# A state-space scan rewritten: decay on ScalarE, drive and sum on GpSimd, gating of z inside the scan

## The chip, the cores and the metric

The kernel runs on one core of a Trainium2 chip. The metric is the device time of one execution in microseconds. Lower is better. The engines are PE (matrix products), DVE (VectorE), ACT (ScalarE), POOL (GpSimd) and SP (a queue that issues DMAs).

## What is computed

One step of a two-layer decoder for 256 prompt tokens and 8 sample tokens. Layer 0 is a state-space mixer and a dense feed-forward block, layer 1 a gating mixer and a mixture of eight experts. The change lies in the mixer of layer 0. With H = 32 heads of 64 rows, 4 groups and 128 state columns it computes

```python
def ssd_recurrent(x, dt, a_neg, Bm, Cm, h0):          # the 8 samples, one token each
    upd = jnp.einsum('bgn,bgrp->bgrpn', bt, xt * dtt[..., None])
    hs = (jnp.exp(dtt * a)[..., None, None] * hs + upd).astype(jnp.float32)
    yt = jnp.einsum('bgn,bgrpn->bgrp', ct, hs)
# both paths, then:
y = y + d_skip[:, None] * xs
yg = y.reshape(b, L, D_INNER) * jax.nn.silu(z)
yg = yg.reshape(b, L, SSD_GROUPS, D_INNER // SSD_GROUPS)
yg = yg * lax.rsqrt(jnp.mean(yg * yg, axis=-1, keepdims=True) + EPS)
yg = yg.reshape(b, L, D_INNER) * gnorm_w
return yg @ w_out, new_ssm, new_conv
```

The prompt goes through the same recurrence in its chunked form (two chunks of 128 tokens, products of decay matrices). The new states of the samples, 16 blocks of 128 rows x 8 samples x 128 columns, are an output.

## The kernel before

The order on each engine is written out by hand, and semaphores tie the engines together. Tokens lie on the free axis: 264 columns are 256 prompt tokens and 8 samples. A weight tile comes in by SP, is split into two parts (`split_1`, L377, on ACT; `split_2`, L389, on DVE or POOL) and is used in three products on PE (L938 to L940). The projection fills `xbc` (16 tiles of x, four of B, four of C). Then the scan runs over 16 steps t, each two heads and one state block; four steps share a group of B and C.

In step t PE makes the log decays (`log_decay`, L1031), the products for y (L1051 to L1054) and the dense tile of z (24 products); once in four steps also the chunk states (L1071, L1076) and copies of the B and C rows over all partitions (L1084). ACT makes the exponentials (L686, L690), copies z out of PSUM (L715), splits a weight tile in odd steps, and makes for each sample b a copy of the old state times its decay into a ring `hd` of four (L725, eight per step). DVE makes `ce` and `mm_` (L1519, L1522), the four segment operations (L1508), y out of PSUM (L1495), the second half of the split, then for each sample the update of the state (L1537: B row times a scalar plus the `hd` copy) and the sum over C times the new state (L1542), and at last the samples' y (L1545), which raises `y_sample`. POOL makes three weighted products per group (`weighted`, L520), and behind `y_sample` it issues the DMA that stores a state block and the one that loads another (L543, L511; three buffers `st`).

Behind the scan come, each for all 16 tiles: Silu of z on ACT (L731), the gating on DVE (L1553), squares on ACT (L738), their sums on PE (L1095), mean, root and reciprocal by group (L742, L1343), the scaling (L1561), the first and second part of the result (L745, L1567). In the middle PE transposes the rows of the new convolution state (L1104), DVE copies them out (L1573), POOL stores them (L551, L552). Then the output projection runs over eight tiles, weight tiles 20 to 27, with the residual on DVE (L1583). The feed-forward block follows.

## Time and profile before

| | before |
|---|---|
| median of 3 runs | 1815.25 us (1813.16 to 1816.39) |
| the profiled execution, its own time | 1813.57 us |
| its span | 1811.5 us |
| busy PE / DVE / ACT / POOL | 1676.7 / 1350.5 / 1094.9 / 227.9 us |

The span is the time from the first to the last instruction of one profiled execution. The busy shares are means over stages with different limits; what a stage waits for is read from its own windows, its timeline and the chain of waits.

### The profile page before, as it was taken

The page shows a single profiled execution, that of the slowest core. Times are in us where ns is not written, and L with a number is a line of the kernel's source. Part 1 is how long each engine was busy: PE and PEld are TensorE (multiplying, and loading weights), DVE is VectorE, ACT ScalarE, POOL GpSimd, SP SyncE. Part 2 cuts the span into 40 slices and gives each one's busy share as a digit, 9 for nine tenths or more (in the row PEclk, how much of TensorE's full clock was granted, in tenths as well). Part 3 has the DMA queues.
Part 4 walks back from the last instruction along what each step waited for, and adds up shares of the span by engine and source line. Part 5 has one row for each costly group of instructions (what it writes and reads, how often), then busy time and mean ns, then how long its engine had stood idle before and what let it go on. Part 6 is the DMA issues. An engine that isn't in the chain of part 4 may idle for free.

```text
span 1811.5 us, 26186 instructions
## 1 busy us (share of the span) xinstructions
PE 1676.7 (93%) x9438; PEld 1435.7 (79%) x9438; DVE 1350.5 (75%) x1733; ACT 1094.9 (60%) x1093; POOL 227.9 (13%) x140
## 2 busy tenths in 40 slices
PE   5898884879999899979999999999999999999995
PEld 4887773869999898958888888888888888888883
DVE  5797788544444676468979878889789888888985
ACT  5555555334443463347767777677777777777774
POOL 1002211025444222300000000000000000000000
PEclk9988787989999999979999999999999999999997
DMA  6345563356647544439999999999999999999995
GB/s 180 117 144 152 165 169 96 106 162 187 172 135 205 187 150 130 144 131 374 356 362 386 352 379 372 357 385 364 349 394 353 372 379 354 377 370 351 392 356 186
DMA packets 246213, 482.38 MB, mean 266 GB/s; under 512 B 10659, under 2 KB 151203, under 8 KB 245835
## 3 DMA queue, kind: packets, MB, share of 16 engines
q1 hardware_dynamic: 233152, 448.00, 70.0%
q0 software_dynamic: 7152, 26.03, 5.3%
q10 hardware_dynamic: 5838, 7.41, 1.2%
q8 instruction: 45, 0.74, 0.2%
q14 instruction: 26, 0.21, 0.0%
HBM read 463.80 MB, written 17.80 MB: 266 GB/s over the span
## 4 chain that ended last, share of the span: by engine, by line
PE 85%; DVE 8%; ACT 3%; DMA 2%; issue 1%; DVEq 0%; SPq 0%; ACTq 0%; POOLq 0%
PE bank L1296 12%; PE bank L1298 12%; PE bank L1297 12%; PE bank L938 8%; PE bank L939 8%; PE bank L940 8%; PE bank L1318 6%; PE bank L1317 6%; PE bank L1319 6%; PE bank L1270 1%; ACT part L377 1%; DVE part L389 1%; PE bank L1084 1%; DVE arena L1405 1%; DVE rs L1343 1%
## 5 line engine op out<-in xcount | busy, mean ns | idle before, releaser
L1896 DVE TENSOR_TENSOR raw_r<-raw_w,part 128x2048 fp32r<-128x2048 f32 x336 | 759.4, 2290 | 129.9 <-ACT part L851 119.0
L851 ACT ACTIVATE part<-raw_w 128x2048 fp32r<-128x2048 f32 x336 | 636.6, 1917 | 164.6 <-DMA raw_w<-in_moe_w_gu_dram 118.3
L1296 PE MATMUL bank<-part,xh 128*128 128x512 f32 x896 | 358.3, 400 | 1.5 <-DVE xl L1851 1.5
L1298 PE MATMUL bank<-part,xl 128*128 128x512 f32 x896 | 354.3, 395 | 0.0
L1297 PE MATMUL bank<-raw_r,xh 128*128 128x512 f32 x896 | 354.3, 395 | 0.0
L938 PE MATMUL bank<-ah,part 128*128 128x264 f32 x928 | 278.5, 300 | 11.4 <-DVE al L1356 8.0
L940 PE MATMUL bank<-al,part 128*128 128x264 f32 x928 | 269.2, 290 | 0.0
L1296 PEld LDWEIGHTS bank<-part,xh 128*128 128x128 f32 x896 | 168.4, 188 | 41.3 <-issue 1.9
L1298 PEld LDWEIGHTS bank<-part,xl 128*128 128x128 f32 x896 | 168.3, 188 | 41.2
L389 DVE TENSOR_TENSOR raw_r<-raw_w,part 128x1536 fp32r<-128x1536 f32 (+2 forms) x65 | 120.7, 1859 | 106.2 <-ACT part L377 105.7
L1297 PEld LDWEIGHTS bank<-raw_r,xh 128*128 128x128 f32 x896 | 168.6, 188 | 39.2
L938 PEld LDWEIGHTS bank<-ah,part 128*128 128x128 f32 x928 | 182.2, 196 | 19.7 <-issue 17.0
L389 POOL TENSOR_TENSOR raw_r<-raw_w,part 128x512 fp32r<-128x512 f32 (+1 forms) x62 | 148.1, 2393 | 300.5 <-ACT part L377 300.5
L940 PEld LDWEIGHTS bank<-al,part 128*128 128x128 f32 x928 | 181.1, 195 | 0.0
L1317 PE MATMUL bank<-part,hEh 128*128 128x512 f32 x448 | 180.3, 402 | 0.0
L377 ACT ACTIVATE part<-raw_w 128x2048 fp32r<-128x2048 f32 (+1 forms) x93 | 167.5, 1811 | 17.6 <-PE bank L940 11.6
L1318 PE MATMUL bank<-raw_r,hEh 128*128 128x512 f32 x448 | 177.0, 395 | 0.0
L1319 PE MATMUL bank<-part,hEl 128*128 128x512 f32 x448 | 176.8, 395 | 0.0
L939 PE MATMUL bank<-ah,raw_r 128*128 128x264 f32 x608 | 174.8, 287 | 0.0
L939 PEld LDWEIGHTS bank<-ah,raw_r 128*128 128x128 f32 x608 | 117.1, 193 | 0.0
L581 POOL DMA_INDIRECT sum_d<-moe,sidx x8 | 12.7, 1586 | 719.0 <-ACT moe L887 719.0
L1319 PEld LDWEIGHTS bank<-part,hEl 128*128 128x128 f32 x448 | 84.0, 187 | 20.5
(361 smaller groups left out, 2315.5 us busy)
## 6 DMA issues: line engine op xcount, KB each, us to landing
raw_w<-in_moe_w_gu_dram SPq DMA_DIRECT2D x227, 1024.0 KB, 5.6
raw_w<-in_moe_w_down_dram SPq DMA_DIRECT2D x112, 1024.0 KB, 5.0
raw_w<-in_ffn_w_gu_dram SPq DMA_DIRECT2D x44, 512.0 KB, 5.3
raw_w<-in_ssd_w_in_dram SPq DMA_DIRECT2D x20, 1024.0 KB, 5.2
raw_w<-in_sgu_w_in_dram SPq DMA_DIRECT2D x16, 1024.0 KB, 5.6
raw_w<-in_ffn_w_down_dram SPq DMA_DIRECT2D x16, 704.0 KB, 4.9
raw_w<-in_state_ssm_dram POOLq DMA_DIRECT2D x16, 512.0 KB, 5.9
out_dram<-raw_w POOLq DMA_DIRECT2D x16, 512.0 KB, 3.9
```

Of the source, the lines that this page charges most:

```text
L389: eng.tensor_tensor(second_half(n, a, b), raw_w[:, q, a:b], first_half(n, a, b).bitcast(F32), ALU.subtract).then_inc(S("part2_pool" if poo ...
L851: act.activation(first_half(ND + n, 0, SLOT), raw_w[:, q, :], ACT.Copy).then_inc(S("part1"), 1)
L938: mm(out, w[0], x[0], start=start, stop=False)
L939: mm(out, w[1], x[0], start=False, stop=False)
L940: return mm(out, w[0], x[1], start=False, stop=stop)
L1296: mm(out, xh[:, k, :], w[0][:, kk, c], start=(k == 0), stop=False)
L1297: mm(out, xh[:, k, :], w[1][:, kk, c], start=False, stop=False)
L1298: ins = mm(out, xl[:, k, :], w[0][:, kk, c], start=False, stop=(k == DT - 1))
L1317: mm(out, hEh[:, kf, :], w[0][:, kk, c], start=(kf == 0), stop=False)
L1318: mm(out, hEh[:, kf, :], w[1][:, kk, c], start=False, stop=False)
L1319: ins = mm(out, hEl[:, kf, :], w[0][:, kk, c], start=False, stop=(kf == ET - 1))
L1896: tt(second_half(ND + n, 0, SLOT), raw_w[:, q, :], first_half(ND + n, 0, SLOT).bitcast(F32), ALU.subtract).then_inc(S("part2"), 1)
```

## The change

The samples' y no longer needs the new state. It is written as decay times (C times the old state) plus drive times (C times B); the second term is prepared once ahead of the scan (`cb`, `cbd`, a product on PE). The sums over C times the state (now L1635) stand ahead of the update.

The update is taken apart. ACT multiplies the state block by its decay in place, eight instructions per step (L741), behind `y_sample` of that step. POOL forms the drive, 128x1024, B rows times `dtx` (L574), and adds it to the decayed block (L577), which raises `h_new`. The B and C rows reach all partitions by DMA from a scratch tensor in memory (`spread`, L553), C in two buffers, B in one (`sbb`), which is refilled behind the last sum of a group. The products of L1084 are gone. The state blocks are loaded and stored by SP, between its weight tiles 17 to 24.

The mask of the decays goes into the log decays on PE as a large negative number, and the subtraction into the bias of four exponentials on ACT (L735) instead of the four segment operations on DVE. z is gated inside the scan: ACT takes a tanh (L753), DVE forms z (L1585) and gates it one step behind (L1592), ACT squares it two steps behind (L721), PE sums the squares. The norm of groups 0 and 1 is finished in steps 10 to 15; groups 2 and 3 follow behind the scan. The first two output tiles start with the first eight inputs (`out_first`), and the rows of the convolution state are transposed between the later output tiles.

ACT, one step of the scan of before, from z's copy to the next (L686 and L690 are the exponentials, L725 the decay copies):

```order
L715 ACTIVATE arena<-bank 128x264
L725 ACTIVATE sq<-raw_w,arena 128x128 x8
L686 ACTIVATE arena<-bank 128x256
L690 ACTIVATE arena<-arena 128x512
L715 ACTIVATE arena<-bank 128x264
L377 ACTIVATE part<-raw_w 128x2048
L725 ACTIVATE sq<-raw_w,arena 128x128 x8
```

The same stretch now (L730 and L735 the exponentials, L741 the decay in place, L753 the tanh, L721 the square):

```order
L730 ACTIVATE arena<-bank 128x256
L735 ACTIVATE arena<-bank,arena 128x128 x4
L741 ACTIVATE raw_w<-raw_w,arena 128x128 x8
L753 ACTIVATE arena<-bank 128x264
L721 ACTIVATE sq<-arena 128x264
L730 ACTIVATE arena<-bank 128x256
L735 ACTIVATE arena<-bank,arena 128x128 x4
L741 ACTIVATE raw_w<-raw_w,arena 128x128 x8
```

The decay stands behind the exponentials of the next step and ahead of the tanh of its own; the copy of z is gone and a square has come in.

POOL, the first steps of the scan of before (L520 the weighted products, L543 and L511 the state transfers):

```order
L520 TENSOR_TENSOR scratch<-raw_w,arena 128x512 x6
L543 DMA out_dram<-raw_w 128x8x128
L511 DMA raw_w<-in_state_ssm_dram 128x8x128
L543 DMA out_dram<-raw_w 128x8x128
L511 DMA raw_w<-in_state_ssm_dram 128x8x128
L543 DMA out_dram<-raw_w 128x8x128
L511 DMA raw_w<-in_state_ssm_dram 128x8x128
L543 DMA out_dram<-raw_w 128x8x128
L511 DMA raw_w<-in_state_ssm_dram 128x8x128
L520 TENSOR_TENSOR scratch<-raw_w,arena 128x512 x3
```

And now (L553 the spreads, L545 the weighted products, L574 the drive, L577 the sum):

```order
L553 DMA raw_w<-bc_d 128x8x128
L574 TENSOR_TENSOR arena<-raw_w,arena 128x1024
L577 TENSOR_TENSOR raw_w<-raw_w,arena 128x1024
L574 TENSOR_TENSOR arena<-raw_w,arena 128x1024
L577 TENSOR_TENSOR raw_w<-raw_w,arena 128x1024
L545 TENSOR_TENSOR scratch<-raw_w,arena 128x512 x3
L574 TENSOR_TENSOR arena<-raw_w,arena 128x1024
L577 TENSOR_TENSOR raw_w<-raw_w,arena 128x1024
L574 TENSOR_TENSOR arena<-raw_w,arena 128x1024
L577 TENSOR_TENSOR raw_w<-raw_w,arena 128x1024
L553 DMA raw_w<-bc_d 128x8x128 x2
```

The state transfers have left the queue; a drive and a sum stand in each step, and the weighted products of the next group between two sums.

DVE, the end of a step and the start of the next, before (L1545 raises `y_sample`, L1537 the updates):

```order
L1545 SCALAR_TENSOR_TENSOR arena<-arena,small 128x8
L1519 TENSOR_TENSOR arena<-arena 128x256
L1522 TENSOR_TENSOR arena<-arena,raw_w 128x512
L1508 TENSOR_SCALAR arena<-bank,arena 128x128 x4
L1495 SCALAR_TENSOR_TENSOR arena<-arena,small,bank 128x256
L389 TENSOR_TENSOR part<-raw_w,part 128x2048
L1537 SCALAR_TENSOR_TENSOR raw_w<-raw_w,arena,sq 128x128 x8
L1542 ISA arena<-raw_w 128x128
```

And now, from the last products with C of a step on (L1641 and L1642 raise `y_sample`):

```order
L1635 ISA arena<-raw_w 128x128
L1635 ISA arena 128x1
L1592 TENSOR_TENSOR arena<-arena 128x264
L1641 TENSOR_TENSOR arena<-arena 128x8
L1642 TENSOR_TENSOR arena<-arena 128x8
L399 TENSOR_TENSOR part<-raw_w,part 128x2048
L1619 TENSOR_TENSOR arena<-arena 128x256
L1624 TENSOR_TENSOR arena<-arena,raw_w 128x512
L1585 SCALAR_TENSOR_TENSOR arena<-arena,bank 128x264
L1575 SCALAR_TENSOR_TENSOR arena<-arena,small,bank 128x256
L1635 ISA arena<-raw_w 128x128
```

The updates are gone, the products with C come right behind z and y, and the gating stands ahead of the operations that raise `y_sample`.

The core of the diff, cut to what the text speaks of:

SP, state blocks between the weight tiles:

```diff
+                if 17 <= n < 25:
+                    states(2 * n - 34)
+                    states(2 * n - 33)
```

POOL, the loop of the scan:

```diff
             for t in range(IT):
...
-                pool.wait_ge(S("y_sample"), t + 1)
-                pool.dma_start(h_out[t], st[:, t % SB]).then_inc(S(f"so{t % SB}"), 16)
...
+                if t % 4 == 2 and g + 1 < G:
+                    weighted(g + 1)
+                pool.wait_ge(S(f"st{t % SB}"), 16 * (t // SB + 1))
+                pool.wait_ge(S("sbb_in"), 16 * (g + 1))
+                pool.wait_ge(S("y_sample"), max(t, 1))
+                own.did(pool.tensor_tensor(drive[g // 3], sbb, dtx[:, t, :].unsqueeze(2).to_broadcast((P, NS, P)), ALU.mult))
+                pool.wait_ge(S("decayed"), t + 1)
+                own.settle()
+                own.did(pool.tensor_tensor(st[:, t % SB], st[:, t % SB], drive[g // 3], ALU.add))
+                own.settle()
+                pool.nop().then_inc(S("h_new"), 1)
+                if t % 4 == 3 and g + 1 < G:
+                    spread(sbb, 0, g + 1, "sbb_in")
```

ACT, the same loop:

```diff
-                    act.activation(zT[:, t, :], psum[(CT + t) % 2][:, 0:T], ACT.Copy).then_inc(S("z_ready"), 1)
...
+                            act.activation(ex[t % 2][:, 2 * h + c, :], psum[2 + t % 2][:, 256 * h + P * c:256 * h + P * c + P],
+                                           ACT.Exp, bias=nla[:, c, 2 * t + h:2 * t + h + 1]).then_inc(S("ex_ready"), 1)
+                if t:
...
+                    act.wait_ge(S("y_sample"), t)
                     for b in range(NS):
-                        n = NS * t + b
-                        if n >= HB:
-                            act.wait_ge(S("upd"), n - HB + 1)
-                        act.activation(hd[:, n % HB, :], st[:, t % SB, b, :], ACT.Copy,
-                                       scale=sexp[:, t, 1, b:b + 1]).then_inc(S("decayed"), 1)
+                        ins = act.activation(st[:, (t - 1) % SB, b, :], st[:, (t - 1) % SB, b, :], ACT.Copy,
+                                             scale=sexp[:, t - 1, 1, b:b + 1])
+                    ins.then_inc(S("decayed"), 1)
...
+                    act.activation(th, psum[(CT + t - 1) % 2][:, 0:T], ACT.Tanh, scale=0.5).then_inc(S("th_ready"), 1)
...
+                if t >= 2:
+                    square(t - 2)
                 if t % 2 == 1 and t < IT - 1:
...
+                if t == 10:
+                    act.wait_ge(S("gms_ready"), 1)
+                    act.activation(rs[:, :, :], rs[:, :, :], ACT.Sqrt).then_inc(S("groot_ready"), 1)
+                if 11 <= t < 15:
+                    first_parts(2 * t - 22, 2 * t - 20)
```

PE, the first two output tiles:

```diff
+                for m in range(2):
+                    both[m] = weight(20 + m)
+                    for k in range(8):
+                        pe.wait_ge(S("yg2"), k + 1)
```

DVE, the loop of the scan and the end of the output projection:

```diff
+                if t:
+                    z_out(t - 1)
+                    y_out(t - 1)
+                if t < IT:
+                    if t % 4 == 0:
+                        dve.wait_ge(S(f"sbc{g % 2}"), 16 * (g // 2 + 1))
+                    dve.wait_ge(S(f"st{t % SB}"), 16 * (t // SB + 1))
+                    for b in range(NS):
+                        own.settle(1)
+                        own.did(dve.tensor_tensor_reduce(junk[:, b % 2], st[:, t % SB, b, :], sbc[:, g % 2, b, :], 1.0, 0.0,
+                                                         ALU.mult, ALU.add, ys[:, b:b + 1]))
                 if t:
...
+                    gated(t - 1)
+                if t < IT:
+                    own.settle()
+                    step(tt(ys, ys, sexp[:, t, 1, :], ALU.mult))
+                    own.did(tt(xbc[:, t, NP_:T], xbc[:, t, NP_:T], ys, ALU.add))
+                    own.settle()
+                    dve.nop().then_inc(S("y_sample"), 1)
                 if t % 2 == 1 and t < IT - 1:
                     split_2(dve, 15 + t // 2)
...
-                    stt(out=st[:, t % SB, b, :], in0=sbc[:, 0, b, :], scalar=dtx[:, t, b:b + 1], in1=hd[:, n % HB, :],
-                        op0=ALU.mult, op1=ALU.add).then_inc(S("upd"), 1)
...
+                if t == 11:
+                    dve.wait_ge(S("groot_ready"), 1)
+                    own.did(dve.reciprocal(rs[:, :, :], rs[:, :, :]))
+                if 11 <= t < 15:
+                    scaled(2 * t - 22)
+                    scaled(2 * t - 21)
...
+            conv_out(5)
+            dve.wait_ge(S("conv_out"), 80)
             norm(1, IT)
```

## Rows read from the trace of the kernel before

**Rows 1.** Stages: start:end, length, busy us of PE, PEld, DVE, ACT, POOL, then clock.
```profile
100.00:128.00 28.00, 24.84 (x198) 23.52 (x196) 25.87 (x58) 16.24 (x23) 0.59 (x1) 0.96 0.52 165
...
150.00:200.00 50.00, 41.20 (x266) 35.63 (x264) 40.02 (x162) 28.08 (x69) 11.49 (x13) 0.83 0.60 170
...
304.00:340.00 36.00, 22.73 (x129) 18.75 (x130) 26.18 (x47) 12.88 (x29) 1.08 (x2) 0.86 0.02 4
```
**Rows 2.** Chain of waits, scan and tail: start us, length us, engine, tile, line.
```profile
127.87 3.78 PE bank L1031 x8
...
139.38 4.13 PE bank L1084 x32
...
153.68 2.29 DVE part L389
...
307.18 2.84 PE bank L1104 x12
```
**Rows 3.** Line L1545 as a whole, and the second output tile on DVE.
```profile
L1545 DVE SCALAR_TENSOR_TENSOR arena<-arena,small x16: 227/227/228, 148.9 to 290.2; 128x8 f32<-128x8 f32 x16
...
340.15 0.43 DVE L1583 TENSOR_TENSOR xT<-xT,bank 128x264 f32<-128x264 f32 x1 [0.79 <-PE bank L940]
```
**Rows 4.** Timelines of GpSimd and of DVE, two splits, 399 to 408 us.
```profile
399.65 1.29 POOL L389 TENSOR_TENSOR raw_r<-raw_w,part 128x512 fp32r<-128x512 f32 x1 [12.83 <-ACT part L377]
403.16 2.87 POOL L389 TENSOR_TENSOR raw_r<-raw_w,part 128x512 fp32r<-128x512 f32 x1 [2.23 <-ACT part L377]
...
399.68 2.87 DVE L389 TENSOR_TENSOR raw_r<-raw_w,part 128x1536 fp32r<-128x1536 f32 x1 [2.52 <-ACT part L377]
...
403.12 1.76 DVE L389 TENSOR_TENSOR raw_r<-raw_w,part 128x1536 fp32r<-128x1536 f32 x1 [0.23 <-ACT part L377]
```
**Rows 5.** GpSimd's weighted products beside the updates: min, median, max ns; one timeline row.
```profile
L520 POOL TENSOR_TENSOR scratch<-raw_w,arena x12: 1038/1044/1083, 127.4 to 222.4; 128x512 f32<-128x512 f32 x12
...
220.44 3.04 POOL L520 TENSOR_TENSOR scratch<-raw_w,arena 128x512 f32<-128x512 f32 x3
...
L1537 DVE SCALAR_TENSOR_TENSOR raw_w<-raw_w,arena,sq x8: 337/338/970, 222.7 to 225.1; 128x128 f32<-128x128 f32 x8
```
**Rows 6.** Timeline of ACT and DVE in the scan and behind it.
```profile
285.56 2.43 ACT L725 ACTIVATE sq<-raw_w,arena 128x128 f32<-128x128 f32 x8
...
301.24 1.28 ACT L742 ACT_TABLE_LOAD   x1
...
225.40 0.28 DVE L1542 CUSTOM_DVE_ANT_0 arena<-raw_w 128x128 f32<-128x128 f32 x1
...
227.27 0.23 DVE L1545 SCALAR_TENSOR_TENSOR arena<-arena,small 128x8 f32<-128x8 f32 x1
227.73 0.43 DVE L1519 TENSOR_TENSOR arena<-arena 128x256 f32<-128x256 f32 x1 [0.23 <-DVE arena L1545]
```
**Rows 7.** Groups by form, 127 to 392 us: count, busy us, mean ns, idle before.
```profile
L1095 PE MATMUL bank<-sq,ones 128*128 128x264 f32 x32 | 12.4, 548 | 13.4 <-ACT sq L738 13.2
...
L1343 DVE RECIPROCAL rs<-rs 128x264 f32<-128x264 f32 x5 | 9.0, 1803 | 6.7 <-ACT rs L742 6.2 <-ACT rs L632 0.5
...
L1561 DVE SCALAR_TENSOR_TENSOR arena<-arena,V,rs 128x264 f32<-128x264 f32 x16 | 6.8, 488 | 0.1
...
L745 ACT ACTIVATE zh<-arena 128x264 fp32r<-128x264 f32 x16 | 6.5, 423 | 9.6 <-DVE arena L1561 9.6
...
L1553 DVE TENSOR_TENSOR arena<-arena 128x264 f32<-128x264 f32 x16 | 5.6, 430 | 0.0
...
L1573 DVE COPY raw_w<-bank 11x512 f32<-11x512 f32 x6 | 3.9, 675 | 1.0 <-PE bank L1104 1.0
```
**Rows 8.** DMA: GpSimd issuing state loads; landing times of two kinds.
```profile
L511 POOL DMA_DIRECT2D raw_w<-in_state_ssm_dram x14 | 12.4, 887 | 0.3 <-issue 0.3
...
raw_w<-in_state_ssm_dram POOLq DMA_DIRECT2D x16, 512.0 KB, 5.9
...
out_dram<-raw_w POOLq DMA_DIRECT2D x1, 36.0 KB, 2.0
```

More of the change, by code:

```diff
@@ L552, in _ @@
-            pool.dma_start(o[5][0, :, 2, :], ncv[3:11, :]).then_inc(S("conv_out"), 16)
-            for n in range(23, SSD_TILES):
-                split_2(pool, n, True)
-            for k in range(SB):
-                pool.wait_ge(S(f"so{k}"), 16 * len(range(k, IT, SB)))
-            pool.wait_ge(S("conv_out"), 48)
-            pool.wait_ge(S("fin_out"), 16 * G)
+                g = t // 4
+                if t % 4 == 0 and g + 1 < G:
+                    if g:
+                        pool.wait_ge(S("y_sample"), 4 * g)
+                    spread(sbc[:, (g + 1) % 2], 1, g + 1, f"sbc{(g + 1) % 2}")
@@ L599, in _ @@
             for k, row in enumerate(("ssd_dt_bias", "ssd_a_log", "ssd_d")):
-                act.dma_start(hrow[k:k + 1, :], i[row]).then_inc(S("v_in"), 16)
+                for w in range(2):
+                    act.dma_start(hrow[k:k + 1, H * w:H * w + H], i[row]).then_inc(S("v_in"), 16)
             act.wait_ge(S("pool_own"), 4)
@@ L677, in _, with first_parts, square @@
             fin_out = o[2][0, 0].rearrange("(g t w) q n -> g (w q) t n", g=G, w=2)
-            misc = 4
             split_1(act, 14)
+            def first_parts(a, b):
+                for n in range(a, b):
+                    act.wait_ge(S("yg_ready"), n + 1)
+                    act.activation(zh[:, n, :], zT[:, n, :], ACT.Copy).then_inc(S("yg1"), 1)
+            def square(n):
+                act.wait_ge(S("gated"), n + 1)
+                if n >= 2:
+                    act.wait_ge(S("sq_used"), n - 1)
+                act.activation(sq[:, n % 2, :], zT[:, n, :], ACT.Square).then_inc(S("sq_ready"), 1)
@@ L727, in _ @@
[L727 to L745 removed]
+                    act.wait_ge(S("la"), t + 1)
@@ new lines, in out_first @@
+            def out_first():
+                pe.wait_ge(S("z_ready"), IT)
+                both = [None, None]
+                for m in range(2):
+                    both[m] = weight(20 + m)
+                    for k in range(8):
+                        pe.wait_ge(S("yg2"), k + 1)
+                        product(psum[m][:, 0:T], [u[:, k, :] for u in both[m]], (zh[:, k, :], zl[:, k, :]), k == 0, False)
+                    if m == 0:
+                        group_square(IT - 1)
+                for k in range(8, IT):
+                    pe.wait_ge(S("yg2"), k + 1)
+                    for m in range(2):
+                        ins = product(psum[m][:, 0:T], [u[:, k, :] for u in both[m]], (zh[:, k, :], zl[:, k, :]), False, k == IT - 1)
+                        if k == IT - 1:
+                            ins.then_inc(S("o_mm"), 1)
@@ L1114, in out_proj @@
                         pe.wait_ge(S("x_ready"), xbase + m - 1)
-                    for c in range(per):
+                    for c in range(per if n > 1 or m >= 2 else 0):
                         w = weight(n0 + per * m + c)
@@ new lines, in y_out, with z_out, gated @@
+                own.settle()
+                dve.nop().then_inc(S("y_done"), 1)
+            def z_out(u):
+                dve.wait_ge(S("th_ready"), u + 1)
+                if u == 12:
+                    dve.wait_ge(S("h_new"), 12)
+                stt(out=zT[:, u, :], in0=th, scalar=1.0, in1=psum[(CT + u) % 2][:, 0:T],
+                    op0=ALU.add, op1=ALU.mult).then_inc(S("z_ready"), 1)
+            def gated(u):
+                dve.wait_ge(S("z_ready"), u + 1)
+                dve.wait_ge(S("y_done"), u + 1)
+                tt(zT[:, u, :], zT[:, u, :], xbc[:, u, :], ALU.mult).then_inc(S("gated"), 1)
@@ L1539, in _ @@
-                for b in range(NS):
-                    dve.wait_ge(S("upd"), NS * t + b + 1)
-                    own.settle(1)
-                    own.did(dve.tensor_tensor_reduce(junk[:, b % 2], st[:, t % SB, b, :], sbc[:, 1, b, :], 1.0, 0.0,
-                                                     ALU.mult, ALU.add, ys[:, b:b + 1]))
-                own.settle()
-                step(stt(out=xbc[:, t, NP_:T], in0=xbc[:, t, NP_:T], scalar=dcol[:, t:t + 1], in1=ys,
-                         op0=ALU.mult, op1=ALU.add))
@@ new lines, in _, with conv_out @@
+            dve.nop().then_inc(S("ssd_over"), 1)
+            mean_square(2)
+            mean_square(3)
+            dve.wait_ge(S("groot_ready"), 2)
+            for g in (2, 3):
+                own.did(dve.reciprocal(rs[:, g % 2, :], rs[:, g % 2, :]))
+                for n in range(4 * g, 4 * g + 4):
+                    scaled(n)
+                for n in range(4 * g, 4 * g + 4):
+                    second_part_z(n)
+            split_2(dve, 22)
+            def conv_out(q):
+                dve.wait_ge(S("misc"), 4 + 2 * G + q + 1)
+                a, b = divmod(q, 4)
+                dve.tensor_copy(ncv[a][:, 512 * b:512 * b + 512], psum[5 + q % 2][0:11, :]).then_inc(S("misc_free"), 1)
+                if q in (3, 5):
+                    dve.wait_ge(S("misc_free"), 4 + 2 * G + q + 1)
```

445 lines of the change are left out of this document (225 added, 220 removed).

## The prediction

> **What bounds the kernel now.** I read the stage table first [rows 1]. The scan (about 128 to 290 us) and the tail behind it are the only stretches that the change rewrites; everything from the second output tile on is bound as before and moves as one block. In the scan no engine is full: of 50 us PE shows 41, DVE 40, ACT 28, POOL 11. So a chain through several engines sets the pace, and the chain of waits names its links [rows 2]: a split of a weight tile (ACT, then 2.29 us on DVE), the update of the states on DVE behind the decay copies of ACT, and once in four steps PE's broadcast of B and C (4.13 us). The first `y_sample` (L1545) stands at 148.9, the last at 290.2 [rows 3]: 15 steps in 141.3, or 9.4 each, with 21 us for the first, counted from the chain's 127.87 [rows 2]. From 290.4 it takes until 340.15 to have the second output tile [rows 3]; there PE shows 22.7 of 36 us and almost no DMA [rows 1], since Silu, gating, squares, roots and splits run one behind the other.
>
> **What the change takes away.** Per step DVE loses eight updates (8 x 0.34 = 2.7 us [rows 5]), the four segment operations, and the wait for them; per group PE loses the broadcast. The first step then has no 4.13 us broadcast and no update ahead of its products: I put it at 9 us instead of 21. Behind the scan the four Silu, the sixteen gatings and half of the normalisation are gone. DVE's own work per step is ce 0.43 [rows 6], mm of twice that width, z and y of the gating's 0.43 each [rows 7], the eight products with C, gating, two small operations and half a split of 2.29, some 7 us. If DVE alone set the pace the scan would be 112 us.
>
> **What takes its place.** The products with C now read the old state, but the decay writes it in place, so the decay of step t waits for `y_sample(t)`; GpSimd's sum waits for the decay; and GpSimd's drive of the next step stands behind that sum in its queue. Neither waits for the next step's products with C, but they share something with DVE. Where a GpSimd and a DVE operation with two SBUF inputs meet, one stands still until the other is through [rows 4]: at 399.65 GpSimd's split took its 1.29 us and DVE's took 2.87 instead of 1.76; at 403.12 DVE came first with 1.76 and GpSimd took 2.87 instead of 1.29. In the scan itself, of eight updates of 0.34 us one took 0.97: it was held while the third weighted product ran [rows 5]. So I charge GpSimd's time to the chain from one `y_sample` to the next:
> - eight decay copies on ACT, 2.43 us for eight [rows 6];
> - GpSimd's sum over 128x1024. No row has that size. Twice the weighted product of 128x512 (1.04 us [rows 5]) is 2.1, twice the split's share of 128x512 (1.29 [rows 4]) 2.6; both inputs are dense as in the split, the output is plain as in the product, so I take 2.3;
> - GpSimd's drive for the next step, with a broadcast operand as in the weighted product: 2.1 (to 2.6). DVE's first product slips in between the two, the other seven come behind;
> - the eight products with C, 1.87 us from the first to the operation behind them [rows 6];
> - gating, 0.43 [rows 7], and two small operations, each 0.46 from start to the next start [rows 6]: 0.92.
> Sum 2.43 + 2.3 + 2.1 + 1.87 + 0.43 + 0.92 = 10.05, against 9.4 before. That is the heart of the forecast: the redesign frees DVE but puts 4.4 us of GpSimd on the path, while 2.7 us of updates left it.
>
> The Trainium skill, "GPSIMD Engine Reference", section "Performance versus the Vector engine", gives 4497 ns for an addition of 2048 fp32 per partition on GpSimd; half, 2.25 us, is an estimate for 1024, and with it for both operations the sum below would be 1.6 us longer.
>
> **The scan's sum.** Sixteen links of 10.05 are 161; the first step has no GpSimd ahead of it, -1. Added to the path:
> - the three later calls of `weighted`, 3.04 us each [rows 5], stand between two sums of GpSimd, +9 (before they ran beside PE);
> - the B operand of the drive has one buffer, re-spread by a DMA issued behind the last sum of a group. A state transfer of the same 512 KB lands in 5.9 us, with 0.9 us for the issue about 7 [rows 8]; the chain covers some 4.5 of it until the next sum, so 3 x 2.3 = +7;
> - odd steps: a split of 2.29 us [rows 2] now also wants the port, ahead of the sum; the decay hides most, +3;
> - steps 10 to 15 also carry the first half of the normalisation: root with one table load to it and one back, 1.28 each [rows 6] and about 0.8; a double reciprocal, 2 x 1.80; eight scalings of 0.49 and eight second parts of the gating's form, 0.43, on DVE, eight first parts of 0.42 on ACT ahead of the decay [rows 7]: 3.4 + 3.6 + 3.9 + 3.4 + 3.4 = 17.7, +1 for the two means;
> - the last decay, z, gating: +5.
> In all 161 - 1 + 9 + 7 + 3 + 18.7 + 5 = 202.7 us. Ahead of it B's and C's product on 8 partitions: three DVE operations, two near the 0.67 of a copy of 11x512 [rows 7] and one near 0.23, with their waits 1.9, in a stage where DVE is busy 25.9 of 28 us [rows 1].
>
> **The tail.** Groups 2 and 3: square 0.42 (a first part's form), sum of squares 0.55 [rows 7], two means 0.9, table load and roots 2.1, then twice a reciprocal 1.80 with four scalings and four second parts (1.95 + 1.72), last products 1.3: 16.2. Both first tiles have had eight of sixteen products by then, so second tile ends 127.87 + 1.9 + 202.7 + 16.2 = 348.7, +8.5 on 340.15. Then the split of tile 22 stands behind the last second part and was hidden before: +1.5. The conv rows leave the gap they filled: twelve transposes 2.84 us [rows 2], queued closely perhaps 0.45 for four, six times, +2.7 on PE; the last copy (0.67 [rows 7]), two DMA issues (at most 0.9 each) and a landing (2.0) [rows 8] now stand ahead of the next norm, of which 1.3 us of PE work hides a part: I take +3.7. Sum +16.4.
>
> Costed at nothing: state transfers on SP's queue, where loads of weight tiles 17 to 24 stand behind waits for `h_new`. Tile 17+k waits for the state of step 2k+1 and is split at step 5+2k, three steps or 30 us later against a load of 5 us; if that cover went, PE would wait for weights. The four exponentials per step on ACT come ahead of the decay and end while DVE works; ACT has 7 of 10 us to do. The reordered constants at the start lie beside loads.
>
> **Time.** The profiled execution took 1813.6 us, 1.7 below the median of the runs. 1813.6 + 16.4 = 1830.0; beside the median 1831.7. I say 1831.
>
> **The rivals.**
> A, DVE's products with C don't lose the port. They are custom operations, and no row shows one beside a GpSimd tensor operation. Then seven products (1.6 to 1.87 us) run under sum and drive in each step that GpSimd sets, some 13 of 16: -23 us, 1808, faster by 0.4%. For it: the missing row. Against: they read two SBUF tensors as the updates do, and those were held [rows 5]. It decides from the point where 9 trains are free (16.4 / 1.87). The Trainium skill, "SBUF — State Buffer", section "Who interferes with whom", says that a DVE instruction with two SBUF inputs contends with a GpSimd instruction that reads SBUF, and that the one that starts first keeps the pair for its whole length. By that rule the products are held and A falls; rows 4 agree for subtraction.
> B, GpSimd is hidden altogether: its work lies under the split and the waits, and the step is decay 2.43, tanh 0.42 (a first part's form), z and y 0.9, products 1.87, gating and the small ones 1.35, or 7.0 us. Then the scan is some 48 us shorter, 1783. Against it stand rows 4 and 5.
> C, GpSimd's long operations cost more than in proportion, or the spread lands late. At 3.0 us each, 16 x 1.6 = +26, or landing at 12 us, 3 x 6 = +18: 1849 to 1857. For it: nothing of that size is in the trace; against: 128x512 is even, 1.04 to 1.08 over twelve [rows 5].
> D, errors of the sum cancel it: saved gaps of the tail are larger than I counted, within 0.2% of before.
> PE's clock is in the range, not a case. In the scan the granted clock is 0.83 [rows 1]; longer steps leave PE idle longer, and if all its work ran at 1.2 GHz, dense tile and y would push some steps, about +7.
>
> **How the numbers follow.** Forecast (+8 to +30 us) 0.58, A 0.16, B 0.07, C 0.12, D 0.07. A and B are faster by over 0.2%, D is within it, forecast and C slower; 0.2% (3.6 us) is about what a measurement of this kernel can tell from no change. A part of A falls short of 0.2%, a part of the forecast comes out ahead: faster 0.23, same 0.08, slower 0.69. Bounds: GpSimd at 2.1 for both is -3, at 2.6 for both +13, the clock +7; downward the range takes in A. So 1803 to 1849, leaving out B and most of C.
>
> **What would show it.** Right: `y_sample` to `y_sample` about 10 us in quiet steps and 13 to 14 in the steps with `weighted`, products with C standing (or beginning) only when GpSimd's operations end, steps 11 to 15 at 13 to 16, first gating of the last step near 330. Wrong: a train of products that runs evenly inside a GpSimd operation (A); steps near 7 us (B); GpSimd rows over 2.8 us, or the drive ending idle time on a DMA of more than 4 us (C). If the scan is 16 x 10 but the total is the same, the tail was sized wrongly.

## The result and the profile after

The changed kernel takes 1835.28 us (median of four runs, 1830.94 to 1835.65) against 1814.20 us before: 1.0112 times, with a 95% interval of 1.0090 to 1.0135. That is slower, by 21 us where I had said 16, and 1835 lies in the range. The profiled execution of after is the quickest of its four runs, 1830.94 us; its own distance to the profiled one of before is 17.4 us, and the account below is for that pair (0.9 us of its sum is made up later).

| stretch (profiled executions) | before | after | difference | forecast |
|---|---|---|---|---|
| to the first operation behind the projection (DVE) | 127.7 | 136.3 | +8.6 | +1.9 |
| first step, to the first `y_sample` | 21.2 | 6.5 | -14.7 | -12 |
| fifteen steps, `y_sample` to `y_sample` | 141.3 | 183.7 | +42.4 | +47.4 |
| last `y_sample` to the third output tile's start | 50.0 | 25.0 | -25.0 | -27.3 |
| from there to the next norm's reciprocal | 48.7 | 55.7 | +7.0 | +6.4 |
| sum | | | +18.3 | +16.4 |

The stages of after, as in [rows 1] (start:end, length, then busy us of PE, PEld, DVE, ACT, POOL, the granted clock, DMA share, GB/s):

```profile
100.00:128.00 28.00, 23.27 (x181) 23.09 (x180) 20.69 (x48) 13.73 (x19) 3.90 (x4) 0.94 0.80 188
...
150.00:200.00 50.00, 40.70 (x255) 34.00 (x253) 40.49 (x119) 29.42 (x85) 22.91 (x14) 0.83 0.65 147
...
250.00:300.00 50.00, 25.39 (x149) 20.28 (x149) 30.47 (x99) 21.34 (x55) 14.63 (x10) 0.73 0.57 128
300.00:335.00 35.00, 20.58 (x116) 17.61 (x117) 25.18 (x61) 14.83 (x46) 17.15 (x8) 0.71 0.45 129
```

GpSimd's 11.5 us of 50 have become 22.9. Between 250 and 335 us no engine is even at three quarters: PE shows 25.4 of 50 us there, and the granted clock of the two windows is 0.73 and 0.71 (before, the window from 250 to 300 us has PE at 34.2 and the clock at 0.76). In the stage ahead of the scan DVE, 25.9 of 28 us before, is down to 20.7, and the DMA engines stand at 0.80 where they stood at 0.52.

`y_sample` is raised behind line L1642 now, the counterpart of [rows 3]; here the line as a whole, and what the long operations cost (by form, 127 to 405 us: busy us, mean ns, idle before):

```profile
L1642 DVE TENSOR_TENSOR arena<-arena x16: 166/168/168, 142.8 to 326.5; 128x8 f32<-128x8 f32 x16
```

```profile
L1635 DVE CUSTOM_DVE_ANT_0 arena<-raw_w 128x128 f32<-128x128 f32 x128 | 49.8, 449 | 23.3 <-DMA raw_w<-in_state_ssm_dram 20.0 <-DVE arena L1575 3.3
...
L577 POOL TENSOR_TENSOR raw_w<-raw_w,arena 128x1024 f32<-128x1024 f32 x12 | 28.7, 2391 | 51.5 <-ACT raw_w L741 50.9
...
L574 POOL TENSOR_TENSOR arena<-raw_w,arena 128x1024 f32<-128x1024 f32 x12 | 23.4, 1949 | 59.0 <-DVEq L1644 36.5 <-issue 20.7 <-POOL raw_w L577 1.6
```

GpSimd's sum takes 2.39 us and its drive 1.95, where I had taken 2.3 and 2.1. (The Trainium skill's "GPSIMD Engine Reference", section "Performance versus the Vector engine", had led to an estimate of 2.25 for each. Their sum is 4.34 against 4.5.) The products with C (L1635) average 449 ns where the same operation took 289 before:

```profile
L1542 DVE CUSTOM_DVE_ANT_0 arena<-raw_w 128x128 f32<-128x128 f32 x128 | 29.4, 289 | 0.6 <-issue 0.6
```

One quiet step, `y_sample` to `y_sample`, in the timeline of after:

```profile
167.30 0.17 DVE L1642 TENSOR_TENSOR arena<-arena 128x8 f32<-128x8 f32 x1
...
167.56 2.44 ACT L741 ACTIVATE raw_w<-raw_w,arena 128x128 f32<-128x128 f32 x8 [7.17 <-DVEq L1644]
...
170.08 2.36 POOL L577 TENSOR_TENSOR raw_w<-raw_w,arena 128x1024 f32<-128x1024 f32 x1 [3.82 <-ACT raw_w L741]
...
170.31 0.43 DVE L1585 SCALAR_TENSOR_TENSOR arena<-arena,bank 128x264 f32<-128x264 f32 x1 [1.66 <-ACT arena L753]
...
171.40 1.19 DVE L1635 CUSTOM_DVE_ANT_0 arena<-raw_w 128x128 f32<-128x128 f32 x1 [0.27 <-DVE arena L1575]
...
172.70 1.90 POOL L574 TENSOR_TENSOR arena<-raw_w,arena 128x1024 f32<-128x1024 f32 x1 [0.27 <-POOL raw_w L577]
...
172.73 2.01 DVE L1635 CUSTOM_DVE_ANT_0 arena<-raw_w 128x128 f32<-128x128 f32 x1
...
175.74 0.42 DVE L1592 TENSOR_TENSOR arena<-arena 128x264 f32<-128x264 f32 x1
176.09 0.15 DVE L1641 TENSOR_TENSOR arena<-arena 128x8 f32<-128x8 f32 x1
176.27 0.17 DVE L1642 TENSOR_TENSOR arena<-arena 128x8 f32<-128x8 f32 x1
```

Here is the chain that the prediction drew. The decay begins when `y_sample` is raised and takes 2.44; GpSimd's sum follows at 170.08. DVE's first product with C begins at 171.40 and takes 1.19 us instead of 0.28, until the sum ends; one slips through, GpSimd's drive begins at 172.70, and the next product stands for 2.01 us until the drive ends. The other products take 0.28 each. But the step is 9.0 us long, not 10.05.

A group boundary, GpSimd in the same view, then SP, then DVE:

```profile
182.04 1.78 POOL L553 DMA_DIRECT2D raw_w<-bc_d  x2 [0.57 <-POOL raw_w L577]
194.22 2.13 POOL L574 TENSOR_TENSOR arena<-raw_w,arena 128x1024 f32<-128x1024 f32 x1 [10.39 <-issue]
196.49 2.66 POOL L577 TENSOR_TENSOR raw_w<-raw_w,arena 128x1024 f32<-128x1024 f32 x1
```

```profile
199.66 0.62 SPq L438 DMA_DIRECT2D raw_w<-in_state_ssm_dram  x1
```

```profile
206.27 0.36 DVE L1635 CUSTOM_DVE_ANT_0 arena<-raw_w 128x128 f32<-128x128 f32 x1 [8.64 <-DMA raw_w<-in_state_ssm_dram]
```

The B rows are sent for at 182.04 and the drive that needs them begins at 194.22 (the profile names no releaser; 10.39 us is the idle time). The sum ends at 199.15, only then is the state of two steps later loaded (199.66), and DVE has stood 8.64 us when its products begin at 206.27. The transfers, to be held against [rows 8], and the loads of weight tiles, of which ACT's split at 106.00 has waited 5.34 us for one:

```profile
raw_w<-in_state_ssm_dram SPq DMA_DIRECT2D x16, 512.0 KB, 5.5
...
raw_w<-bc_d POOLq DMA_DIRECT2D x8, 512.0 KB, 12.9
```

```profile
106.00 1.91 ACT L390 ACTIVATE part<-raw_w 128x2048 fp32r<-128x2048 f32 x1 [5.34 <-DMA raw_w<-in_ssd_w_in_dram]
```

### The profile page after: what moved, and what is told of

Same layout as the page of the kernel before. It is cut to its first block, busy times and chain, and to the rows that moved or that the text cites. A ratio compares the mean times of both kernels' runs of the same rounds, so it can differ in the third digit from the quotient of the medians.

```text
span 1829.2 us, 25766 instructions
## 1 busy us (share of the span) xinstructions
PE 1662.8 (91%) x9328; PEld 1422.8 (78%) x9328; DVE 1339.0 (73%) x1587; ACT 1088.2 (59%) x1120; POOL 275.6 (15%) x151
## 4 chain that ended last, share of the span: by engine, by line
PE 76%; DVE 3%; ACT 2%; issue 1%; DMA 1%; POOL 0%; DVEq 0%; ACTq 0%; SPq 0%; POOLq 0%
PE bank L1352 12%; PE bank L1354 11%; PE bank L1353 11%; PE bank L968 7%; PE bank L969 7%; PE bank L970 7%; PE bank L1374 6%; PE bank L1373 6%; PE bank L1375 6%; PE bank L1326 1%; ACT part L390 1%; PE bank L1220 1%; PE bank L958 1%; PE bank L1297 0%; DVE arena L1635 0%
```

## The experiments

Three causes were to be told apart. P is the one on record: GpSimd holds up DVE's products, and so the path (the texts on record call what the two engines share the port). S is the transfer of the B and C rows, 12.9 us from issue to landing. R is the ring of the state buffers: a load stands on SP's queue behind a store, and that behind a sum. All runs are compared with the 1835 us of the changed kernel; the kernel of before, run beside them, had medians of 1814.3 to 1816.0 us. The four runs of after spread over 4.7 us, and a good part of such a spread lies ahead of the scan: after, e1 and e4 have the same instructions up to the first `y_sample`, and yet it stands at 142.8, 139.8 and 146.3 us in their profiled executions. So a difference of under some 3 us is not told from no change, and what a run does to the scan is read from its fifteen steps.

The steps, from the starts of the operation that raises `y_sample` (us; the boundary columns are steps 5 and 6, and 9 and 10, together):

| kernel | first `y_sample` | two steps behind each of two boundaries | steps 11 to 15 | a quiet step | fifteen steps |
|---|---|---|---|---|---|
| after | 142.8 | 25.9, 27.1 | 68.4 | 9.0 | 183.7 |
| e1 | 139.8 | 21.3, 21.4 | 67.4 | 9.0 | 177.9 |
| e4 | 146.3 | 17.6, 20.4 | 59.8 | 6.3 | 152.4 |
| e9 | 143.3 | 24.8, 26.0 | 68.9 | 9.0 | 184.0 |
| e12 | 138.2 | 21.4, 21.2 | 53.8 | 9.0 | 163.5 |
| e10 | 138.9 | 22.5, 20.3 | 52.4 | 6.9 to 8.7 | 154.7 |

**e1, the B rows once.**

```diff
-                pool.wait_ge(S("sbb_in"), 16 * (g + 1))
+                pool.wait_ge(S("sbb_in"), 16)
...
-                if t % 4 == 3 and g + 1 < G:
-                    spread(sbb, 0, g + 1, "sbb_in")
```

> Leaves out the second to fourth transfer of the B rows (groups 1 to 3 then use group 0's B), so the drive never waits for a transfer inside the scan. Theory S (the transfer of the B rows, which landed in 12.9 us and not in the 5.9 that I charged, sets the steps at the group boundaries): the three boundary pairs fall from 26 to 18 us each, about -26, so 1809 against the changed kernel's 1835. Theory P (what I put on record: the boundary costs 7 us in all, the rest is GpSimd's time on the port): -7, 1828.

1827.59 us, -7.7. In the profiled pair 3.0 us of the difference lie ahead of the first `y_sample`, where e1 changes nothing, and 5.8 in the fifteen steps. So the boundaries cost about what the forecast had for them (7), though for another reason. The transfer takes 12.9 us and not 5.9, but a link hidden behind it was already long: without the wait the second step of a boundary is still 12.3 us, since the three weighted products now stand in it. And while GpSimd waits for the transfer, it holds nothing up. In after the first step of a boundary has its products run evenly and takes 6.4 us, where e1 takes 9.0:

```profile
185.29 0.17 DVE L1642 TENSOR_TENSOR arena<-arena 128x8 f32<-128x8 f32 x1
...
189.40 0.29 DVE L1635 CUSTOM_DVE_ANT_0 arena<-raw_w 128x128 f32<-128x128 f32 x1 [0.27 <-DVE arena L1575]
...
191.65 0.17 DVE L1642 TENSOR_TENSOR arena<-arena 128x8 f32<-128x8 f32 x1
```

**e2, the first transfers later.**

```diff
-            spread(sbc[:, 0], 1, 0, "sbc0")
-            spread(sbb, 0, 0, "sbb_in")
             weighted(0)
+            pool.wait_ge(S("part1"), 13)
+            spread(sbc[:, 0], 1, 0, "sbc0")
+            spread(sbb, 0, 0, "sbb_in")
```

> Computes everything. The first two transfers of the B and C rows are issued only behind the split of weight tile 12, and the third behind the first drive, so that they no longer run beside the loads of weight tiles 10 to 13. Theory S: the wait for weight tile 10 (5.3 us) and most of the late start of the scan (136.3 instead of 127.7) go, -6 to -8, so 1828. Rival: the scan starts late because of the new operations on DVE ahead of it; then nothing moves, 1835.

1832.35 us, -2.9 where S gave -6 to -8; beside the kernel of before it is 1.0108 where after is 1.0112, so the time shows no change. The trace shows why: no split of tiles 10 to 13 waits for a load any more, and the wait has moved to tile 14 (ACT's timeline):

```profile
133.04 1.91 ACT L390 ACTIVATE part<-raw_w 128x2048 fp32r<-128x2048 f32 x1 [5.20 <-DMA raw_w<-in_ssd_w_in_dram]
```

So the wait moves with the transfers. In e12, where they begin one tile later, no split ahead of the scan waits and the first `y_sample` is at 138.2.

**e3, other source rows.**

```diff
-                pool.dma_start(dst, bc_d[:, 512 * w + P * g:512 * w + P * g + P].unsqueeze(0).to_broadcast((P, NS, P))
-                               ).then_inc(S(sem), 16)
+                other = i["state_ssm"][0].rearrange("b (t w) q n -> t (w q) b n", w=2)
+                pool.dma_start(dst, other[4 * w + g]).then_inc(S(sem), 16)
```

> The transfers of B and C rows read 512 KB of the state input, every row from another address, instead of the same eight 512-byte rows for all partitions (B and C are then wrong numbers). If the shared source rows make the transfer slow: it lands in about 6 us, boundaries and start lose 6 to 7 us each, 1835 - 4 x 6 = 1811. If the queue or the size of the pieces makes it slow: 13 us and 1835 as before.

1825.99 us, -9.3, where the shared rows as a cause gave -24. The same queue, size and pieces land in 7.8 us when every row comes from another address (the GpSimd queue's row of the state input; 12.9 with the shared rows):

```profile
raw_w<-in_state_ssm_dram POOLq DMA_DIRECT2D x8, 512.0 KB, 7.8
```

No split of a weight tile waits ahead of the scan any more: the first `y_sample` is at 137.7, 5.1 us earlier than in after, while the fifteen steps are only 2.1 shorter (the two boundaries 24.2 and 24.1). So most of the slowness goes with the source, and most of what it costs lies ahead of the scan. The rows of e3 come from another tensor as well as from other addresses, so the sharing alone is not shown, and why such a transfer is slow was not tried.

**e4, no drive and no sum.** e1 without GpSimd's two operations; the stored states are then only decayed.

```diff
-                own.did(pool.tensor_tensor(drive[g // 3], sbb, dtx[:, t, :].unsqueeze(2).to_broadcast((P, NS, P)), ALU.mult))
...
-                own.did(pool.tensor_tensor(st[:, t % SB], st[:, t % SB], drive[g // 3], ALU.add))
```

> As e1, and GpSimd's drive and sum are left out too, so that the stored states are only decayed. Against e1 it shows what GpSimd's two operations cost the path. Theory P: a quiet step falls from 9 to about 7 us and the products with C run evenly, 16 x 2 = -32 against e1, some 1777. Rival B (GpSimd's work lies beside other work): within 4 us of e1.

1801.14 us, 26.5 under e1 (P gave 32; the 1777 counts from the 1809 that e1 did not reach) and 0.9933 of the kernel of before (0.9909 to 0.9956). A quiet step is 6.3 us instead of 9.0. The products with C, e1 and then e4 (by form):

```profile
L1633 DVE CUSTOM_DVE_ANT_0 arena<-raw_w 128x128 f32<-128x128 f32 x128 | 61.9, 543 | 6.1 <-DVE arena L1573 4.1 <-DMA raw_w<-in_state_ssm_dram 2.0
```

```profile
L1629 DVE CUSTOM_DVE_ANT_0 arena<-raw_w 128x128 f32<-128x128 f32 x128 | 30.2, 299 | 12.2 <-DMA raw_w<-in_state_ssm_dram 8.4 <-DVE arena L1569 3.8
```

543 ns against 299: 31 us of standing in 128 products. P is a real cost, 2.7 us a step. It is not 4.3, GpSimd's whole time, since a part of it lies under tanh, z and y.

**e5, a buffer for each group's B rows.** As e1, with nothing left out: groups 1 and 3 use space that is free then, and all four transfers are issued a group ahead.

```diff
-                own.did(pool.tensor_tensor(drive[g // 3], sbb, dtx[:, t, :].unsqueeze(2).to_broadcast((P, NS, P)), ALU.mult))
+                own.did(pool.tensor_tensor(drive[g // 3], b_rows[g], dtx[:, t, :].unsqueeze(2).to_broadcast((P, NS, P)), ALU.mult))
```

> Computes everything. Each group's B rows go to a buffer of their own (two of them in space that is free at that time), transferred a group ahead, so that no drive waits for a transfer inside the scan. e1 without leaving anything out. Theory: the re-spread costs what e1 showed, 8 us, so 1827. Rival: the transfers cost by their traffic and not by the wait; then it stays at 1835.

1834.79 us: nothing. The theory fell, and the rival's number came: a fourth transfer now runs beside the weight loads ahead of the scan, where two splits wait, and inside it DVE waits 7.4 us for state loads.

```profile
107.35 1.91 ACT L392 ACTIVATE part<-raw_w 128x2048 fp32r<-128x2048 f32 x1 [5.92 <-DMA raw_w<-in_ssd_w_in_dram]
...
123.76 1.92 ACT L392 ACTIVATE part<-raw_w 128x2048 fp32r<-128x2048 f32 x1 [3.93 <-DMA raw_w<-in_ssd_w_in_dram]
```

The first `y_sample` is at 147.3, 4.5 later than in after (e4, with three transfers there, has 146.3), and the fifteen steps take 182.9 us where e1 takes 177.9. A wait that is taken away does not help as long as its traffic falls on another.

**e6 and e8, the update on DVE.** e6 is e5 with eight updates on DVE in place of GpSimd's two operations, two steps behind; the first transfers start behind the split of tile 13, and GpSimd makes the weighted products of the next group at the start of a group. e8 adds the spacing of the inner normalisation.

```diff
+                    own.did(stt(out=st[:, u % SB, b, :], in0=b_rows[u // 4][:, b, :], scalar=dtx[:, u, b:b + 1],
+                                in1=st[:, u % SB, b, :], op0=ALU.mult, op1=ALU.add))
...
+                if t >= 2:
+                    update(t - 2)
```

```diff
-                if 11 <= t < 15:
-                    first_parts(2 * t - 22, 2 * t - 20)
+                if 12 <= t < 16:
+                    first_parts(2 * t - 24, 2 * t - 22)
...
+                if t in (11, 12):
+                    dve.wait_ge(S("groot_ready"), 1)
+                    own.did(dve.reciprocal(rs[:, t - 11, :], rs[:, t - 11, :]))
```

> Computes everything. e5, and GpSimd's drive and sum are replaced by eight updates on DVE (B row times a scalar plus the decayed block), put two steps behind, where DVE otherwise waits for decay and tanh; the first two transfers start behind the split of tile 13. Theory P (GpSimd's hold on the port sets 9.0 us per quiet step, 6.3 without it as in e4): most of an update of 2.4 us hides in DVE's wait of 1.7 to 1.9 us, a step of about 7, so 16 x 2 less than e5, about 1797. Rival: DVE's queue is the bound once the updates are back in it: 6.3 + 2.4 = 8.7 us a step, about 1822.

> Computes everything. e6, with the work of the inner normalisation spread out: the reciprocal in two halves in steps 11 and 12 ahead of z, first parts on ACT one step later than the scalings they wait for, second parts one step behind those. Theory: in steps 11 to 15 ACT stands at its first parts until DVE has done the reciprocal, and with it the next exponentials; spaced, the 22 us that these steps cost over quiet ones fall by 8 to 12, so about 10 under e6. Rival: it is DVE's own time (17 us of work); then within 3 us of e6.

1855.51 and 1845.20 us. e6 missed by 58 us, past its rival too: most steps are 12 to 16 us long. DVE's waits name a cause that neither theory had (what waited, for whom, us, times, longest):

```profile
DVE arena L1638 <- DMA raw_w<-in_state_ssm_dram: 66.1, 13, 6.6
```

That is R: the update stands two steps behind, the load behind the update, and three buffers don't cover that. e8's difference to e6, -10.3, is what was expected; 8.5 of it lie in steps 11 to 15 (81.9 to 73.4). Its reason can be read in e4, where ACT's next exponential (L724) stands behind a first part (L708), that behind a scaling, and that behind DVE's double reciprocal:

```profile
254.10 3.45 DVE L1647 RECIPROCAL rs<-rs 128x528 f32<-128x528 f32 x1
...
258.11 0.83 ACT L708 ACTIVATE zh<-arena 128x264 fp32r<-128x264 f32 x2 [6.25 <-DVE arena L1599]
258.85 0.37 ACT L724 ACTIVATE arena<-bank 128x256 f32<-128x256 f32 x1
```

**e9, e10, e11, loads ahead.** One change of order on SP; e9 is the changed kernel with it, e10 is e8 with it, e11 the changed kernel with it, e2's delay and e8's spacing.

```diff
-                sp.wait_ge(S("h_new"), t + 1)
-                sp.dma_start(h_out[t], st[:, t % SB]).then_inc(S(f"so{t % SB}"), 16)
                 if t + SB - 1 < IT:
                     if t >= 1:
                         sp.wait_ge(S(f"so{(t - 1) % SB}"), 16 * ((t - 1) // SB + 1))
                     state_in(t + SB - 1)
+                sp.wait_ge(S("h_new"), t + 1)
+                sp.dma_start(h_out[t], st[:, t % SB]).then_inc(S(f"so{t % SB}"), 16)
```

> Computes everything. The changed kernel with one change of order on SP: the load of state t+2 is issued as soon as its buffer's store is done, ahead of the wait for the sum of step t, and not behind the store of step t. Theory R (the products with C wait for a state load whose issue stands behind the sum of two steps before): DVE's 20 us of waiting for state loads go and, since GpSimd's late sum no longer holds up DVE, some 12 of them show, 1823. Rival: the late sum holds the next steps anyway by GpSimd's queue; 1835 within 3 us.

1829.40 us, -5.9 in the medians, half; but the two profiled executions are level (1830.86 and 1830.94), and so are the fifteen steps (184.0 and 183.7), so the trace does not show where it would lie. DVE's wait for state loads fell from 20.0 to 5.8 us, but the second step of the boundary stays long (18.4 instead of 19.5), as GpSimd works off what the late transfer held back: behind the late sum come the next drive and sum, and DVE's products stand for them (the waits of after and e9, then GpSimd and DVE in e9).

```profile
DVE arena L1635 <- DMA raw_w<-in_state_ssm_dram: 20.0, 4, 10.7
```

```profile
DVE arena L1635 <- DMA raw_w<-in_state_ssm_dram: 5.8, 2, 4.3
```

```profile
201.58 1.89 POOL L574 TENSOR_TENSOR arena<-raw_w,arena 128x1024 f32<-128x1024 f32 x1 [0.27 <-POOL raw_w L577]
203.62 2.41 POOL L577 TENSOR_TENSOR raw_w<-raw_w,arena 128x1024 f32<-128x1024 f32 x1
```

```profile
203.76 2.41 DVE L1635 CUSTOM_DVE_ANT_0 arena<-raw_w 128x128 f32<-128x128 f32 x1
```

> Computes everything. e8 with the same order on SP. In e8 DVE waited 72 us for state loads, as the update stands two steps behind and the load behind the update. Theory R: with the load issued a step earlier the ring of three buffers allows a step of 8 to 9 us instead of 13, 14 steps x 4.5 = 60 less than e8, about 1785, faster than both kernels. Rival: store 3.7 and load 6 us one behind the other still set the step; then about 10 us a step, 1805.

1797.15 us: 48 under e8, 0.9909 of the kernel of before (0.9892 to 0.9925). Faster than both kernels, and computing everything. The wait is down from 72 to 7.4 us, and a quiet step is 6.9 (from 159.12 to 166.04), with the products running evenly:

```profile
159.12 0.17 DVE L1648 TENSOR_TENSOR arena<-arena 128x8 f32<-128x8 f32 x1
...
159.38 2.45 ACT L735 ACTIVATE raw_w<-raw_w,arena 128x128 f32<-128x128 f32 x8 [3.67 <-DVEq L1650]
...
160.38 2.18 DVE L1609 SCALAR_TENSOR_TENSOR raw_w<-raw_w,arena 128x128 f32<-128x128 f32 x8
...
162.71 0.43 DVE L1577 SCALAR_TENSOR_TENSOR arena<-arena,bank 128x264 f32<-128x264 f32 x1 [0.15 <-DVE raw_w L1609]
...
163.79 0.29 DVE L1641 CUSTOM_DVE_ANT_0 arena<-raw_w 128x128 f32<-128x128 f32 x1 [0.26 <-DVE arena L1569]
...
165.29 0.28 DVE L1641 CUSTOM_DVE_ANT_0 arena<-raw_w 128x128 f32<-128x128 f32 x1
...
166.04 0.17 DVE L1648 TENSOR_TENSOR arena<-arena 128x8 f32<-128x8 f32 x1
```

The update (160.38) lies where DVE would otherwise wait for decay and tanh. Not all steps are like that one: eight of the fifteen take 10 to 13.5 us, which is why 1785 was not reached.

> Computes everything. The changed kernel with three repairs at once: loads ahead as in e9, the first transfers of B and C late as in e2, and the inner normalisation spaced as in e8. GpSimd keeps drive and sum. Theory: -12 for the loads, -8 for the spacing, -3 for the start, about 1812, level with the kernel of before and not under it, since the port still costs 2.7 us per quiet step. Rival: the repairs overlap and less than half is seen, 1825.

1819.64 us, 1.0029 of before (1.0016 to 1.0041). Between the two: the spacing shows (steps 11 to 15 went from 68 to 58 us), the second steps of the boundaries hardly do (18.1 and 19.6), and the start is 2.3 us earlier with a wait of 5.7 us at tile 14, as in e2.

**e12, all repairs, the update still on GpSimd.** e11 with e5's buffers, the first transfers behind the split of tile 13.

```diff
+                    spread(b_rows[g + 1], 0, g + 1, f"sbc{(g + 1) % 2}")
...
+                if t == 0:
+                    spread(sbc[:, 1], 1, 1, "sbc1")
+                    spread(b_rows[1], 0, 1, "sbc1")
```

> Computes everything. All that e10 has (own buffers for the B rows, late first transfers, state loads ahead, inner normalisation spaced), but drive and sum stay on GpSimd as in the changed kernel, so that it stands against e10 by the engine of the update alone. Theory P (the port): a quiet step stays at 9.0 us where e10 has 7 to 8.7, about +14 over e10, 1811. Rival: with the waits for transfers gone GpSimd's work is hidden, and it comes within 4 us of e10's 1797.

1803.92 us, 0.9944 of before (0.9924 to 0.9963): also faster than the kernel of before, and 6.8 behind e10, half of what P gave (their two intervals just touch). The two differ by more than the engine of the update: in e10 it stands two steps behind, and the weighted products stand elsewhere in GpSimd's queue. The buffers that were worth nothing in e5 are worth, together with the first transfers one tile later, 15.7 us against e11; in the profiled pair 2.3 of it lie ahead of the first `y_sample` and 9.4 in the fifteen steps. The products still stand (574 ns), a quiet step is still 9.0, while DVE waits for no state load any more:

```profile
L1647 DVE CUSTOM_DVE_ANT_0 arena<-raw_w 128x128 f32<-128x128 f32 x128 | 65.9, 574 | 6.3 <-DVE arena L1582 4.7 <-DMA raw_w<-bc_d 1.6
```

Against 290 ns in e10 that is 36 us of standing for the update on GpSimd. e10 pays 37 us of DVE's own time for it instead, some of it where DVE had nothing to do:

```profile
L1609 DVE SCALAR_TENSOR_TENSOR raw_w<-raw_w,arena 128x128 f32<-128x128 f32 x96 | 28.6, 371 | 0.1
...
L1609 DVE SCALAR_TENSOR_TENSOR raw_w<-arena,raw_w 128x128 f32<-128x128 f32 x32 | 8.7, 346 | 0.0
```

## Why the prediction was right, and where it was not

**The sign and the size** came out, the distribution only in part. The table of the result shows it: two stretches were under-priced or over-priced by 5 to 7 us each, and these met. That the total came so close is in part luck.

**The link.** I had 10.05 us against 9.4 before and called it the heart of the forecast. The quiet link is 9.0. Decay 2.44 and sum 2.36 were sized well, and the drive took 1.90 where 2.1 was charged. Two terms failed. One is "the eight products with C, 1.87 us": the prediction says that the first slips in ahead of the drive, and yet charges all eight behind it; when the drive ends at 174.60, two are through and the third is ending, and gating begins 1.14 us later. The other is "two small operations, each 0.46": the second starts 0.18 us behind the first, and the decay 0.26 behind that, 0.44 in place of 0.92 (the 0.46 was the distance to an operation that waited for a semaphore). Against these 1.2 us (0.73 and 0.48) stand 0.34 for the hand-overs from decay to sum and from sum to drive, which were not charged. So a quiet step of after is no longer than the mean step of before, and 15 x 1.05 = 16 us of the forecast did not come: taken by itself, the link is not what makes the kernel slower than before. What made the fifteen steps 42 us longer is what stands beside the quiet links: 48.7 us, where I had 37.7 (weighted 9, transfer 7, splits 3, steps 10 to 15 18.7). The prediction's signs say the same: quiet steps were to be about 10 us, and the steps with `weighted` 13 to 14; they are 9.0, and 13.5, 19.5 and 20.8.

**P as a cause** was right all the same: the products with C stand while GpSimd reads, shown in the timeline by single products of 1.19 and 2.01 us, and by e4, where a step is 2.7 us shorter. This settles rival A: it fell. (The Trainium skill, "SBUF — State Buffer", section "Who interferes with whom", had said so of DVE instructions with two SBUF inputs; these custom operations agree with it, at 543 ns against 299.) Rival B fell with it. But P alone does not make the change slower: e12 keeps GpSimd's two operations and is faster than the kernel of before.

**The transfer of the B rows.** The step that failed is "a state transfer of the same 512 KB lands in 5.9 us". It landed in 12.9, as rival C had feared, and C's sign is in the trace: the drive at 194.22 stood idle for 10.39 us, and the sign was more than 4. Yet the wait cost 5.8 us of the fifteen steps and not 18 (e1), because GpSimd holds up nothing while it waits and the weighted products then set the next step. In the row of the sum, +7 was right by luck. What I had not seen at all is the same transfers ahead of the scan: they hold up weight tile 10 (5.3 us) and are some 5 of the +8.6 that I had at +1.9. With other rows (e3) the first `y_sample` is 5.1 us earlier than in after, with later transfers (e12) 4.6.

**State loads.** Their ring was costed at nothing, with loads of weight tiles in mind. In after DVE waits 20 us for them, behind the late sums. Taking 14 of the 20 away (e9) did not shorten the fifteen steps, since GpSimd's late work holds the same step; in e6 and e8 the same ring was the bound, as e10 shows with 48 us.

**Steps 11 to 15.** 18.7 us were charged for the normalisation; the steps exceed quiet ones by 68.4 - 45 = 23.4, the last boundary among them. That ACT's queue carries the wait on to the next exponentials was not in the sum; spaced, the same steps are 8.5 us shorter in e8 and 10 in e11.

**The tail and the convolution rows** came as worked out: -25.0 against -27.3 and +7.0 against +6.4, with 0.44 us for four transposes (I had 0.45), and the last copy and transfer ahead of the norm:

```profile
359.17 0.44 PE bank L1157 x4
...
401.55 0.67 DVE arena L1676
...
404.13 2.06 DMA out_dram<-arena
```

**What stays open**: why e10 and e12 have steps of 10 to 13 us behind a change of group beyond the weighted products, and how much of the transfer's 12.9 us is left with other causes than the shared rows (7.8 with distinct rows of another tensor, 5.5 to 5.9 for a state load; the shared rows themselves landed in 12.5 us in e4 and in 9.4 in e10, both without GpSimd's drive and sum).

## What to carry to other kernels

Work that is moved to GpSimd is not off the path when, as here, DVE's next operations read two SBUF tensors: charge it, less the part that lies beside work of DVE that it does not hold up (here 2.7 of 4.3 us a step remained). A redesign that shortens one chain brings transfers and queue orders of its own; here these cost about as much as GpSimd's hold (e12 against after: 31 us without touching the arithmetic; e4 against e1: 26.5). A single repair can show nothing (e5) until the wait that takes its place is repaired too, so try them together before a design is given up.

## What the runs showed of the hardware

A transfer of 512 KB to 128 partitions whose source is eight shared rows of 512 bytes took 12.9 us (9.4 in e10), against 7.8 us with distinct rows of another tensor on the same queue, and other loads were slower beside it: the three dense weight tiles sent for between 80 and 100 us landed in 11.4 us (median), where they took 5.1 before and 5.4 with the distinct rows. GpSimd's product with a broadcast operand was quicker than its sum of two dense ones over the same 128x1024: 1.90 to 1.95 against 2.36 to 2.39 us. DVE's products with C, which read two SBUF tensors, stood in a quiet step until GpSimd's operation ended (1.19 and 2.01 us instead of 0.28), while z and y, which read a tensor from PSUM (`bank`) and one from SBUF, took 0.43 and 0.47 us beside the same sum.
